# Experts of a mixture layer: TensorE takes the products of a weight block's high part first and waits for its low part only behind them

## The chip, the core and the metric

The kernel runs on one core of one Trainium2 chip. The metric is the device time of one execution in microseconds. Three runs of the kernel before gave 1818.94, 1822.58 and 1826.84 us, so the median is 1822.58 us.

## The reference

One inference step of a two-layer backbone in float32, for 128 context tokens and 256 latent tokens of width 1024. Layer 0 is attention and retention followed by a dense SwiGLU; layer 1 is attention followed by a top-2-of-8 expert SwiGLU. The change touches the experts alone:

```
def _swiglu(h, w_gu, w_down):
    g, u = jnp.split(h @ w_gu, 2, axis=-1)
    return (jax.nn.silu(g) * u) @ w_down

for e in range(N_EXPERTS):           # 8 experts, D_FF_EXPERT = 2816
    out = out + comb[..., e:e + 1] * _swiglu(h, w_gu[e], w_down[e])
```

Each expert has 1024 x 5632 gate and up weights and 2816 x 1024 down weights, all float32.

## The kernel before

**Precision.** A float32 product is made of three products in the faster float32r type. Both operands are split into a high part (the value rounded to float32r) and a low part (the value minus the high part), and TensorE sums high x high, high x low and low x high in one PSUM bank. The helper mm3 (lines 534, 535 and 536) issues these three matmuls in the order: left high with weights high, left high with weights low, left low with weights high. The left operand (eT or eF, the expert's tokens) is what TensorE loads as its stationary operand; the weights are what it streams, 512 columns at a time. Every matmul has a weight load of its own, so an operand used twice in a row is loaded twice.

**Blocks.** An expert's weights come in 66 blocks of 128 partitions x 1024 floats (512 KB). Blocks 0 to 43 are gate and up: six stages of 512 columns (the last of 256), in each stage the gate blocks and then the up blocks, four of each (two in the last stage). Blocks 44 to 65 are down. A block of 512 columns holds two rows of products, so six matmuls; a block of the short stage holds four rows of 256 columns, so twelve matmuls; a down block holds two halves of 512 columns, each into a PSUM bank of its own, so six matmuls.

**Who does what to a block.** SyncE (SP) loads block b into one of 11 raw buffers (rawb, rawx; lines 672 and 677) as soon as TensorE has finished block b - 11. ScalarE (ACT) makes the high part, moe_hi at line 503: it waits until the block has landed and until TensorE has finished block b - 3, since there are only three buffers of whi and wlo. VectorE (DVE) makes the low part, moe_lo at line 507, as soon as the high part is there (semaphore hi_done). TensorE waits for the low part (semaphore lo_done, line 1221 in begin) ahead of the block's first matmul, and tells that the block is done (semaphore pe_used) behind its last one. So one block goes through four engines, and a buffer comes free only at TensorE's end.

**What else the engines do in an expert**, in the order in which each engine's program has it. ScalarE: the silu of a stage's gate once TensorE has finished one block of the up half (lines 1675 and 1676), the high part of the turned activations (1667 and 1669), the copy of the last expert's result (yr, 1641). VectorE: the gate times up product (2161 and 2162) and the low part of the turned activations (2167). TensorE: at the start of some blocks four transposes of the activations (turn, line 1207), or of the next expert's tokens (turn_rows, 1182), ahead of its wait for the block. GpSimd moves the token rows in and out over its own queue.

**Two bodies.** Each expert's program exists twice. An expert with more than 128 tokens takes the body with `more` set: its overflow tokens go through extra float32 matmuls on the raw weights (lines 1244 and 1262), so TensorE works longer on each block. The others take the body without. A third path (extra, from line 1267) is for over 160 tokens.

The functions that the change touches are expert, with begin inside it, and the helper mm3 that expert no longer calls.

Of the kernel before, what the change touches and what calls it, by code (L numbers as in the profile page):

```python
# [17 lines left out]
KD = D // P  # L18
# [32 lines left out]
DB = FF // P  # L51
EB = GB + DB
# [11 lines left out]
B_MOE = B_OUT1 + 2 * SB  # L64
# [93 lines left out]
def build(nc, a, outs):  # L158
# [9 lines left out]
    with ExitStack() as ctx:  # L168
        def sem(name):
            return ctx.enter_context(nc.semaphore(name))  # L170
# [3 lines left out]
        def sb(name, shape, dt=F32, at=None):  # L174

            n = 4 * int(np.prod(shape[1:]))
            n = (n + 31) // 32 * 32
            o = top[0] if at is None else at
            h = nc.alloc_sbuf_tensor_at(name, shape, dt, offset=o)
            if at is None:  # L180
                top[0] = o + n
            return h
# [7 lines left out]
        whi = sb("whi", [P, HL, BLK], F32R)  # L190
        wlo = sb("wlo", [P, HL, BLK], F32R)
        eT_hi = sb("eT_hi", [P, KD, P], F32R, at=top[0])
        hT_hi = sb("hT_hi", [P, KD, T * P], F32R)
        eT_lo = sb("eT_lo", [P, KD, P], F32R, at=top[0])
# [28 lines left out]
        eF_hi = sb("eF_hi", [P, DB, P], F32R)  # L223
        eF_lo = sb("eF_lo", [P, DB, P], F32R)
# [90 lines left out]
        ps = ctx.enter_context(nc.psum_tensor("ps", [P, 8, 512], F32))  # L315

        def cst(name):
            o, n = CONSTS[name]
            base = CONSTS["ropec"][0]
            return keep[:, o:o + n] if o < base else more[:, o - base:o - base + n]  # L320
# [7 lines left out]
        hi_done = sem("hi_done")  # L328
# [158 lines left out]
        def moe_raw(j):  # L487

            return rawb[:, j % RM, :] if j % RM < RAW else rawx[:, j % RM - RAW, :]

        def moe_slot(i):

            return (B_MOE + i) % HL

        def moe_cols(buf, j, n):
            return buf[:, moe_slot(j), :].rearrange("p (k n) -> p k n", n=n)
# [35 lines left out]
        def mm3(out, l_hi, l_lo, r_hi, r_lo, start, stop):  # L532

            nc.tensor.matmul(out, l_hi, r_hi, start=start, stop=False)  # L534
            nc.tensor.matmul(out, l_hi, r_lo, start=False, stop=False)  # L535
            return nc.tensor.matmul(out, l_lo, r_hi, start=False, stop=stop)  # L536
# [280 lines left out]
        def _(pe):  # L817
# [353 lines left out]
            def gather_all(part):  # L1171

                for k in range(3 * part, min(3 * part + 3, KD)):
                    for m in range(T):
                        mm = nc.tensor.matmul(ps[:, GATHER_BANK[part], (k % 3) * CAP:(k % 3 + 1) * CAP],
                                              h[:, m, k * P:(k + 1) * P], oh[:, m, :], start=(m == 0), stop=(m == T - 1))
                return mm

            def turn_rows(half):

                for c in range(4):
                    mm = nc.tensor.transpose(ps[:, 6 + half, c * P:(c + 1) * P],
                                             xr[:, (4 * half + c) * P:(4 * half + c + 1) * P], ident)
                return mm

            def turn_over():

                for k in range(KD):
                    mm = nc.tensor.transpose(ps[:, 3, 2 * P + k * OV:2 * P + (k + 1) * OV], xro[:, k * P:(k + 1) * P],
                                             ident[0:OV, 0:OV])  # L1190
                return mm

            def expert(e, more):

                if more and e:
                    pe.wait_ge(xro_in, 16 * e)
                    turn_over().then_inc(go_ps, 1)
                else:
                    pe.sem_inc(go_ps, 1)
                pe.wait_ge(ga_lo, e * 2 + 2)  # L1200

                def turn(s):
                    pe.wait_ge(e_gu, e * NS + (s + 1))
                    if s >= 2:
                        pe.wait_ge(e_flo, e * NS + (s - 1))
                    for c in range(WIDTH[s] // P):
                        mm = nc.tensor.transpose(ps[:, 6 + s % 2, c * P:(c + 1) * P], eg[:, c * P:(c + 1) * P], ident)  # L1207
                    if more:
                        if s:
                            pe.wait_ge(e_fhi, e * NS + s)  # L1210
                        mm = nc.tensor.transpose(ps[:, 3, P:2 * P], og[:, :], ident)
                    mm.then_inc(e_ft, 1)

                def begin(b):
                    if b in GATHER and e + 1 < E:
                        pe.wait_ge(e_flo, e * NS + NS)
                        pe.wait_ge(xr_in, 16 * (e + 1))
                        turn_rows(GATHER[b]).then_inc(ga_ps, 1)
                    if b in EXPERT_TURN:
                        turn(EXPERT_TURN[b])  # L1220
                    pe.wait_ge(lo_done, e * EB + (B_MOE + b + 1 + RAW))

                for s, g, j0, nb, o, n in FF_PH:
                    rows = BLK // n
                    for i in range(nb):
                        b = j0 + i
                        begin(b)
                        for kk in range(rows):
                            k = i * rows + kk
                            if k == 0 and s:  # L1230
                                pe.wait_ge(e_gu if g else e_sg, e * NS + s)
                            mm = mm3(ps[:, g, 0:n], eT_hi[:, k, :], eT_lo[:, k, :], moe_cols(whi, b, n)[:, kk, :],
                                     moe_cols(wlo, b, n)[:, kk, :], k == 0, k == KD - 1)
                        if more:
                            if b == 0:
                                pe.wait_ge(go_ev, e + 1)
                                pe.wait_ge(yo_ev, e + 1)
                            if g and s and not i:
                                pe.wait_ge(e_fhi, e * NS + s)
                            for kk in range(rows):  # L1240
                                k = i * rows + kk
                                for q in range(GROUPS[n]):
                                    c = kk * n + q * P
                                    mm = nc.tensor.matmul(ps[q * OV:(q + 1) * OV, 2 + g, 0:P], oT[:, k, :],  # L1244
                                                          moe_raw(b)[:, c:c + P], start=(k == 0), stop=(k == KD - 1))
                        mm.then_inc(pe_used, 1)
                for j in range(DB):
                    b = GB + j
                    begin(b)
                    if j == 0:  # L1250
                        pe.wait_ge(e_sg, e * NS + NS)
                        if e:
                            pe.wait_ge(y_ev, e)
                    if j % 4 == 0:
                        pe.wait_ge(e_flo, e * NS + (j // 4 + 1))
                    w_hi, w_lo = (moe_cols(w, b, 512) for w in (whi, wlo))
                    for half in range(2):
                        mm = mm3(ps[:, 4 + half, :], eF_hi[:, j, :], eF_lo[:, j, :], w_hi[:, half, :], w_lo[:, half, :],
                                 j == 0, j == DB - 1)
                    if more:  # L1260
                        for q in range(4):
                            mm = nc.tensor.matmul(ps[q * OV:(q + 1) * OV, 2, 0:2 * P], oF[:, j, :],  # L1262
                                                  moe_raw(b)[:, q * 2 * P:(q + 1) * 2 * P], start=(j == 0),
                                                  stop=(j == DB - 1))
                    mm.then_inc(pe_used, 1)
# [73 lines left out]
            for rnd in range(2):  # L1339
                for g in range(4):  # L1340
                    k = 4 * rnd + g
                    pe.wait_ge(nv0, KD * 3 + k + 1)
                    pe.wait_ge(nv1, KD * 3 + k + 1)
                    mm = nc.tensor.matmul(ps[32 * g:32 * (g + 1), 4, 0:T * P], wr[:, k, :], vT[:, k, :], start=(rnd == 0),
                                          stop=(rnd == 1))
# [11 lines left out]
            for t in range(T):  # L1357
                mm = nc.tensor.matmul(ps[:, 5, t * E:(t + 1) * E], lgT[:, t * P:(t + 1) * P], cst("fold"), start=True, stop=True)
# [5 lines left out]
            for t in range(T):  # L1364
                for m in range(t + 1):
                    mm = nc.tensor.matmul(ps[:, 5, (8 + t) * E:(9 + t) * E], cst("before") if m == t else cst("ones"),
                                          msk[:, m, :], start=(m == 0), stop=(m == t))
            for m in range(T):
                mm = nc.tensor.matmul(ps[:, 5, 12 * E:13 * E], cst("ones"), msk[:, m, :], start=(m == 0), stop=(m == T - 1))
# [8 lines left out]
            for part in range(3):  # L1378
                mm = gather_all(part)
# [983 lines left out]
```

## Time and profile before

| what | value |
|---|---|
| median of three runs | 1822.58 us (1818.94 to 1826.84) |
| span of the profiled execution, first to last instruction | 1823.2 us |
| TensorE matmuls busy in the span | 1679.7 us (92%) |
| VectorE, ScalarE busy | 1109.7 us (61%), 979.6 us (54%) |
| mean granted TensorE clock | 0.962 |
| experts, from their first matmul to the last | 878.37 to 1778.01 us |

The profile is of one execution. The page gives no other time for that execution than its span. A matmul's record starts when it starts, but its end is modelled and overlaps the next one, so the time that one matmul takes from the engine is read from one start to the next and not from its duration. "Idle before" names what ended the idle time in front of an instruction. A row of windows gives the stretch and its length, then the busy time and (x) the number of instructions of PE, PEld, DVE, ACT and POOL, then the granted TensorE clock, the DMA engines' busy share and their GB/s. The share can read over 1.

### The profile page before, as it was taken

What the parts mean: (1) busy time and instruction counts of PE and PEld (TensorE: products, weight loads), DVE (VectorE), ACT (ScalarE), POOL (GpSimd) and SP (SyncE); (2) the same over time, 40 slices, a digit from 0 to 9 for tenths busy, and PEclk for the clock granted to TensorE, in tenths of its full rate; (3) what the DMA queues carried; (4) which work ended last, traced back from release to release, by engine and by line L of the source; (5) the groups of instructions that cost most, each with busy time, mean ns of one, the idle gap of its engine ahead of it and who ended that gap; (6) DMA issues with size and microseconds to landing.
All of it is one profiled execution on the core that took longest, in us unless ns stands there. A gap on an engine that the chain in (4) does not pass through costs nothing.

```text
span 1823.2 us, 26716 instructions
## 1 busy us (share of the span) xinstructions
PE 1679.7 (92%) x10020; PEld 1270.2 (70%) x10021; DVE 1109.7 (61%) x1373; ACT 979.6 (54%) x1395; POOL 145.5 (8%) x222
## 2 busy tenths in 40 slices
PE   4999898999998998997999999999999999999990
PEld 2678477888886785566666567578777777778770
DVE  2234754344334434843566466589888889888883
ACT  3443444333322434644455455587777787788771
POOL 3000003000000502500200000000000000000002
PEclk8999899999999999998999999999999999999995
DMA  9763547743433545813677787799999999999973
GB/s 327 245 209 124 185 131 253 263 127 116 127 116 104 163 127 167 261 70 139 236 242 225 235 240 227 247 347 349 381 342 383 344 377 356 364 365 349 362 267 119
DMA packets 190687, 438.12 MB, mean 240 GB/s; under 512 B 15472, under 2 KB 34992, under 8 KB 190560
## 3 DMA queue, kind: packets, MB, share of 16 engines
q1 hardware_dynamic: 176640, 394.31, 63.7%
q0 software_dynamic: 13920, 42.03, 6.9%
q8 instruction: 90, 1.47, 0.3%
q14 instruction: 37, 0.30, 0.0%
HBM read 411.19 MB, written 25.11 MB: 239 GB/s over the span
## 4 chain that ended last, share of the span: by engine, by line
PE 80%; DVE 7%; ACT 5%; DMA 4%; issue 3%; POOL 0%; SPq 0%; DVEq 0%; ACTq 0%; POOLq 0%
PE ps L534 23%; PE ps L535 21%; PE ps L536 21%; PE ps L1244 3%; DVE wlo L507 3%; ACT whi L503 2%; DMA rawb<-in_mod_w 2%; PE ps L833 2%; PE ps L871 1%; PE ps L1262 1%; PE ps L1207 1%; DMA rawb<-in_ev_w_in 1%; PE ps L858 1%; DVE a_neg L1991 1%; PE ps L975 1%
## 5 line engine op out<-in xcount | busy, mean ns | idle before, releaser
L507 DVE TENSOR_TENSOR wlo<-rawb,whi 128x1024 fp32r<-128x1024 f32 x288 | 349.9, 1224 | 113.4 <-ACT whi L503 109.1
L503 ACT ACTIVATE whi<-rawb 128x1024 fp32r<-128x1024 f32 x288 | 303.4, 1061 | 132.6 <-PE ps L536 56.7
L484 DVE TENSOR_TENSOR wlo<-rawb,whi 128x1024 fp32r<-128x1024 f32 x128 | 158.0, 1235 | 306.9 <-ACT whi L479 306.0
L507 DVE TENSOR_TENSOR wlo<-rawx,whi 128x1024 fp32r<-128x1024 f32 x240 | 291.3, 1224 | 84.0 <-ACT whi L503 80.4
L534 PE MATMUL ps<-whi,eT_hi 128*128 128x512 f32 (+1 forms) x768 | 307.3, 400 | 13.7 <-DVE wlo L507 10.2
L503 ACT ACTIVATE whi<-rawx 128x1024 fp32r<-128x1024 f32 x240 | 252.8, 1061 | 109.6 <-PE ps L536 51.2
L479 ACT ACTIVATE whi<-rawb 128x1024 fp32r<-128x1024 f32 x128 | 135.6, 1060 | 322.1 <-PE ps L536 266.2
L535 PE MATMUL ps<-wlo,eT_hi 128*128 128x512 f32 (+1 forms) x768 | 288.6, 376 | 0.0
L536 PE MATMUL ps<-whi,eT_lo 128*128 128x512 f32 (+1 forms) x768 | 287.6, 374 | 0.0
L534 PE MATMUL ps<-whi,hT_hi 128*128 128x512 f32 (+1 forms) x672 | 260.4, 388 | 10.8 <-DVE hT_lo L1853 10.2
L535 PE MATMUL ps<-wlo,hT_hi 128*128 128x512 f32 (+1 forms) x672 | 255.5, 380 | 0.0
L536 PE MATMUL ps<-whi,hT_lo 128*128 128x512 f32 (+1 forms) x672 | 255.5, 380 | 0.0
L534 PEld LDWEIGHTS ps<-whi,eT_hi 128*128 128x128 f32 x768 | 145.1, 189 | 77.3 <-DVE wlo L507 38.8
L536 PEld LDWEIGHTS ps<-whi,eT_lo 128*128 128x128 f32 x768 | 145.4, 189 | 27.5
L535 PEld LDWEIGHTS ps<-wlo,eT_hi 128*128 128x128 f32 x768 | 145.8, 190 | 18.4
L534 PEld LDWEIGHTS ps<-whi,hT_hi 128*128 128x128 f32 x672 | 127.4, 190 | 42.0 <-issue 18.5
L534 PE MATMUL ps<-whi,eF_hi 128*128 128x512 f32 x352 | 146.4, 416 | 0.2
L536 PEld LDWEIGHTS ps<-whi,hT_lo 128*128 128x128 f32 x672 | 127.2, 189 | 24.2
L535 PEld LDWEIGHTS ps<-wlo,hT_hi 128*128 128x128 f32 x672 | 127.5, 190 | 22.7
L535 PE MATMUL ps<-wlo,eF_hi 128*128 128x512 f32 x352 | 139.3, 396 | 0.0
L536 PE MATMUL ps<-whi,eF_lo 128*128 128x512 f32 x352 | 139.2, 395 | 0.0
L534 PEld LDWEIGHTS ps<-whi,eF_hi 128*128 128x128 f32 x352 | 66.1, 188 | 37.8 <-issue 13.6
(297 smaller groups left out, 1864.8 us busy)
## 6 DMA issues: line engine op xcount, KB each, us to landing
rawb<-in_od_moe_w_gu SPq DMA_DIRECT2D x192, 512.0 KB, 6.2
rawx<-in_od_moe_w_gu SPq DMA_DIRECT2D x160, 512.0 KB, 6.1
rawb<-in_mod_w SPq DMA_DIRECT2D x96, 512.0 KB, 5.6
rawb<-in_od_moe_w_down SPq DMA_DIRECT2D x96, 512.0 KB, 4.9
rawx<-in_od_moe_w_down SPq DMA_DIRECT2D x80, 512.0 KB, 5.2
rawb<-in_ev_ffn_w_gu SPq DMA_DIRECT2D x44, 512.0 KB, 3.8
rawb<-in_od_w_qkv SPq DMA_DIRECT2D x24, 512.0 KB, 3.8
rawb<-in_ev_w_in SPq DMA_DIRECT2D x22, 512.0 KB, 4.9
```

Source lines behind the costliest of these rows:

```text
L479: nc.scalar.activation(whi[:, r, :], rawb[:, s, :], ACT.Copy).then_inc(hi_done, 1)
L484: nc.vector.tensor_tensor(wlo[:, r, :], rawb[:, s, :], whi[:, r, :].bitcast(F32), ALU.subtract).then_inc(lo_done, 1)
L503: nc.scalar.activation(whi[:, moe_slot(i), :], moe_raw(j), ACT.Copy).then_inc(hi_done, 1)
L507: nc.vector.tensor_tensor(wlo[:, moe_slot(i), :], moe_raw(i % EB), whi[:, moe_slot(i), :].bitcast(F32), ALU.subtract).then_inc(lo_done, 1)
L534: nc.tensor.matmul(out, l_hi, r_hi, start=start, stop=False)
L535: nc.tensor.matmul(out, l_hi, r_lo, start=False, stop=False)
L536: return nc.tensor.matmul(out, l_lo, r_hi, start=False, stop=stop)
L833: mm = nc.tensor.matmul(ps[32 * g:32 * (g + 1), bank, 0:2 * P], cs[:, k, :], raw[:, 2 * P * g:2 * P * (g + 1)], start=(k == 0), stop=(k == ...
L858: mm = nc.tensor.matmul(ps[:, gate_bank(gi, p), 2 * P * c:2 * P * (c + 1)], ident[:, 32 * g + kind:32 * g + kind + 1].to_broadcast([P, P]) ...
L871: mm = nc.tensor.matmul(out, x[:, t, k * P:(k + 1) * P], dgx[:, t, :], start=True, stop=True)
L975: nc.tensor.matmul(ps[:, u, 0:hi - lo], qT[r, i % 2, t * P:(t + 1) * P], kT[r, sl, lo:hi], start=True, stop=True).then_inc(at_s, 1)
L1244: mm = nc.tensor.matmul(ps[q * OV:(q + 1) * OV, 2 + g, 0:P], oT[:, k, :], moe_raw(b)[:, c:c + P], start=(k == 0), stop=(k == KD - 1))
```

## The change

In the body of every expert, the wait ahead of a block is for the high part instead of the low part. TensorE then does all products that read the high weights (left high, then left low, for each row or half), then waits for the low part, then does all products that read the low weights.

```diff
                     if b in EXPERT_TURN:
                         turn(EXPERT_TURN[b])
+                    pe.wait_ge(hi_done, e * EB + (B_MOE + b + 1))
+
+                def low_part(b):
                     pe.wait_ge(lo_done, e * EB + (B_MOE + b + 1 + RAW))
...
-                            mm = mm3(ps[:, g, 0:n], eT_hi[:, k, :], eT_lo[:, k, :], moe_cols(whi, b, n)[:, kk, :],
-                                     moe_cols(wlo, b, n)[:, kk, :], k == 0, k == KD - 1)
+                            w_hi = moe_cols(whi, b, n)[:, kk, :]
+                            nc.tensor.matmul(ps[:, g, 0:n], eT_hi[:, k, :], w_hi, start=(k == 0), stop=False)
+                            nc.tensor.matmul(ps[:, g, 0:n], eT_lo[:, k, :], w_hi, start=False, stop=False)
+                        low_part(b)
+                        for kk in range(rows):
+                            k = i * rows + kk
+                            mm = nc.tensor.matmul(ps[:, g, 0:n], eT_hi[:, k, :], moe_cols(wlo, b, n)[:, kk, :],
+                                                  start=False, stop=(k == KD - 1))
...
                     for half in range(2):
-                        mm = mm3(ps[:, 4 + half, :], eF_hi[:, j, :], eF_lo[:, j, :], w_hi[:, half, :], w_lo[:, half, :],
-                                 j == 0, j == DB - 1)
+                        y = ps[:, 4 + half, :]
+                        nc.tensor.matmul(y, eF_hi[:, j, :], w_hi[:, half, :], start=(j == 0), stop=False)
+                        nc.tensor.matmul(y, eF_lo[:, j, :], w_hi[:, half, :], start=False, stop=False)
+                    low_part(b)
+                    for half in range(2):
+                        mm = nc.tensor.matmul(ps[:, 4 + half, :], eF_hi[:, j, :], w_lo[:, half, :], start=False,
+                                              stop=(j == DB - 1))
```

The number of matmuls and of weight loads stays as it was. The third path (extra) stays as it was.

## Rows read from the trace of the kernel before

**Rows 1.** The page's busy times and the span in 40 slices.

```profile
PE 1679.7 (92%) x10020; PEld 1270.2 (70%) x10021; DVE 1109.7 (61%) x1373; ACT 979.6 (54%) x1395; POOL 145.5 (8%) x222
...
PEclk8999899999999999998999999999999999999995
DMA  9763547743433545813677787799999999999973
```

**Rows 2.** Windows of experts 0, 2 and 4: engines' busy us, clock, DMA.

```profile
878.37:1030.23 151.86, 149.42 (x1345) 97.23 (x1345) 91.81 (x98) 80.31 (x97) 11.05 (x9) 1.00 0.80 257
...
1183.18:1282.40 99.22, 97.64 (x451) 77.09 (x451) 86.56 (x86) 77.52 (x93) 3.57 (x7) 1.00 0.98 349
...
1381.61:1481.04 99.43, 97.69 (x451) 76.89 (x451) 88.12 (x87) 79.02 (x95) 3.57 (x7) 1.00 1.01 364
```

**Rows 3.** Waits, 1183 to 1778 us (experts 2 to 7): us, times, longest.

```profile
ACT whi L503 <- PE ps L536: 107.9, 269, 1.5
...
PEld ps L534 <- DVE wlo L507: 42.7, 103, 0.8
...
PE ps L534 <- DVE wlo L507: 10.2, 35, 0.3
```

**Rows 4.** The same view for 878 to 1183 us, experts 0 and 1.

```profile
PEld ps L534 <- DVE wlo L507: 3.4, 13, 0.4
```

**Rows 5.** Timeline of TensorE, expert 4: end of block 12 to start of 15.

```profile
1400.99 0.39 PE L536 MATMUL ps<-whi,eT_lo 128*128 128x512 f32 x1
...
1401.21 0.39 PE L534 MATMUL ps<-whi,eT_hi 128*128 128x512 f32 x1
...
1402.35 0.39 PE L536 MATMUL ps<-whi,eT_lo 128*128 128x512 f32 x1
1402.49 0.19 PEld L534 LDWEIGHTS ps<-whi,eT_hi 128*128 128x128 f32 x1 [0.18 <-DVE wlo L507]
1402.58 0.41 PE L534 MATMUL ps<-whi,eT_hi 128*128 128x512 f32 x1
...
1403.75 0.39 PE L536 MATMUL ps<-whi,eT_lo 128*128 128x512 f32 x1
...
1404.44 0.50 PE L534 MATMUL ps<-whi,eT_hi 128*128 128x512 f32 x1 [0.30 <-DVE wlo L507]
1404.77 0.40 PE L535 MATMUL ps<-wlo,eT_hi 128*128 128x512 f32 x1
```

**Rows 6.** Timeline of ScalarE and VectorE there; x2 is blocks 15 and 16.

```profile
1401.41 0.60 ACT L1675 ACTIVATE eg<-ps 128x512 f32<-128x512 f32 x1 [0.24 <-PE ps L536]
...
1401.91 0.27 ACT L1676 ACTIVATE og<-ps 128x128 f32<-128x128 f32 x1
1402.06 2.01 ACT L503 ACTIVATE whi<-rawb 128x1024 fp32r<-128x1024 f32 x2
...
1403.16 2.36 DVE L507 TENSOR_TENSOR wlo<-rawb,whi 128x1024 fp32r<-128x1024 f32 x2 [0.73 <-ACT whi L503]
```

**Rows 7.** Timeline of TensorE, expert 4: down block 44 and the start of 45.

```profile
1448.89 0.40 PE L536 MATMUL ps<-whi,eF_lo 128*128 128x512 f32 x1
1449.13 0.40 PE L534 MATMUL ps<-whi,eF_hi 128*128 128x512 f32 x1
...
1449.59 0.39 PE L536 MATMUL ps<-whi,eF_lo 128*128 128x512 f32 x1
1450.01 0.50 PE L534 MATMUL ps<-whi,eF_hi 128*128 128x512 f32 x1
```

**Rows 8.** Windows: two stretches of expert 4's gate and up blocks.

```profile
1395.00:1415.00 20.00, 19.70 (x90) 15.46 (x89) 17.91 (x19) 16.20 (x22) 0.00 (x0) 1.00 1.05 385
...
1384.00:1434.00 50.00, 48.58 (x212) 37.32 (x211) 44.27 (x45) 40.17 (x49) 3.01 (x6) 1.00 1.03 370
```

**Rows 9.** SyncE's waits; line 672's loads to landing; 1183 to 1778 us.

```profile
SPq L672 <- PE ps L536: 222.1, 253, 2.7
...
DMA to landing us min/median/max: 4.3/6.5/10.1
```

## The prediction

> **What bounds the kernel now.** I read the 40 slices first, then windows by expert, then the waits, then the timeline of one stretch.
>
> The slices show TensorE busy in 92% of the span, and the DMA engines near full in the last third, where the experts are [rows 1]. The clock is granted in full in both light experts shown and in expert 0, so nothing is to be got from the clock there [rows 2]. By windows the experts fall in two kinds. Two heavy ones, experts 0 and 1, have over 128 tokens and run the overflow matmuls: 151.9 us for the first, at a DMA share of 0.80. The six others are light: 99.2 and 99.4 us for the two shown, at a DMA share of about 1 [rows 2]. The change touches all eight, and the two kinds answer differently.
>
> In the light experts TensorE waits for one thing only: the low part of a weight block. 35 waits stand before a matmul and 103 before a weight load [rows 3]. In the heavy ones that view has no such wait of a matmul at all, and 13 short ones of a weight load, 3.4 us together [rows 4]: there the conversions run ahead.
>
> The timeline shows how a stall arises. Steady matmuls start every 0.228 us: block 13 starts at 1401.21, block 14 six matmuls later at 1402.58 [rows 5]. Then ScalarE does the silu of the gate (0.60 and 0.27 us), which its program has ahead of block 15's high part. So that one starts at 1402.06 and is there just before 1403.16, where VectorE takes it up; the low part is there at 1404.44, when TensorE's weight load starts [rows 5, 6]. TensorE had started the last matmul of block 14 at 1403.75 and could have gone on at 1403.98. ScalarE itself had waited for TensorE to free a buffer [rows 3]: it is a loop of TensorE, ScalarE, VectorE, and each turn of it that carries extra work is late.
>
> **The change part by part.**
>
> What a long stall costs: from 1403.75 to 1404.44 is 0.69 us where 0.23 is usual, 0.46 lost, and the next start comes 0.33 later instead of 0.23, 0.10 more. That is 0.56 us [rows 5]. The view has 35 such waits with a mean of 0.29 us, which is what the wait in this stall shows too (0.30) [rows 3, 5]: 35 x 0.56 = 19.6 us. Shorter stalls stand at the first down blocks, where the short stage's silu and its gate product come in between: block 45 starts 0.42 after the matmul ahead of it, 0.19 lost, and with the same 0.10 behind it 0.29 [rows 7]. I count two of these per light expert, blocks 45 and 46, 12 x 0.28 = 3.4 us. Sum 23.0 us, 3.8 per light expert. The other waits of weight loads I cost at nothing: at 1402.49 a load came 0.18 us late and its matmul still started 0.23 after the one before [rows 5]. They can't hold much more: 103 waits less 0.18 us each leave 42.7 - 18.5 = 24.2 us [rows 3], and with all 3.4 us of the heavy experts [rows 4] 27.6 us at most.
>
> Does the change take all of it away? With it, block 15 needs its high part at 1403.98; it is there at 1403.16, 0.82 us early. Four matmuls on the high part take 4 x 0.228 = 0.91 us, so the low part is needed at 1404.89 and is there at 1404.44, 0.45 us early [rows 5, 6]. In the short stage eight matmuls come first, half as wide. The down stalls are smaller, so their margin is larger. What is late next would be VectorE or ScalarE by load: 88.1 and 79.0 us busy in expert 4 [rows 2] against 99.4 - 3.8 = 95.6 us, 92% and 83%. They fit.
>
> The added wait: one more per block, 528 in all. Behind the mid-block wait stand the block's low products and then the next block's transposes; ScalarE's third block on and SyncE's eleventh block on wait for its end through pe_used. A wait already satisfied costs nothing at a block's start: 1400.99 to 1401.21 is 0.22 us [rows 5]. A wait that holds costs 0.10 behind it. Bounds 0 and 528 x 0.10 = 53 us; I take 0, since the low part is early by 0.45 us at the worst kind of place.
>
> The new order in a down block changes PSUM bank three times instead of once. A change of bank shows 0.24 us (1448.89 to 1449.13) where 1449.13 to 1449.59 has two intervals of 0.23 [rows 7]. Bounds 0 and 22 x 8 x 2 x 0.01 = 3.5 us; I take 0, since 0.01 is the view's rounding. No gain can come of it. Matmuls and weight loads stay the same in number. The heavy experts gain nothing: no matmul waits there.
>
> What the faster TensorE triggers: SyncE issues a load when TensorE ends a block, and waits for nothing else [rows 9], so loads come faster too. Expert 4 moves 364 GB/s x 99.43 us = 36.2 MB [rows 2]. At the best sustained rate shown, 385 GB/s over 20 us, that takes 94.0 us; at the 370 of 50 us with GpSimd's transfers among them, 97.8 us [rows 8]. TensorE wants it in 95.6. There is a reserve: a block's load is issued ten blocks before its matmuls, 10 x 1.50 = 15.0 us, lands in 6.5 us in the median and 10.1 at worst [rows 9], and ScalarE starts 2.4 us ahead of TensorE (1402.06 to 1404.44) [rows 5, 6]. So 6.1 us are spare in the median and 2.5 at worst; ten blocks of 1.45 us take off 0.5, and a queue nearer to full lands later. Bounds for what this gives back: 0 and 97.8 - 95.6 = 2.2 us per expert. I take 1 us, the middle, in experts 3 to 7, 5 us. Expert 2 follows a heavy one with the queue at 0.80 [rows 2] and pays nothing.
>
> The Trainium skill's page "DMA: Bandwidth & Descriptors" (section "Where 436 GB/s comes from") says that for transfers from HBM the HBM side binds at about 358 GB/s per core; its section "Measured" has 425 for a core whose neighbour is idle. By the first figure the light experts are at their end already and the sum is 1822.6 us; by the second the DMA takes nothing back. The trace lies between them: 385 GB/s stand over 20 us [rows 8].
>
> **Sum.** 23.0 - 5 = 18 us off the profiled execution, 1823.2 to 1805.2 us of span. The median of the runs lies 0.6 us below that span; the page gives no other time of that execution. So 1804.6 us.
>
> **Rivals.**
>
> *The DMA queue becomes the bound.* For it: a share of 1.0 in the light experts, landings up to 10.1 us [rows 2, 9]. Against it: SyncE and ScalarE wait for TensorE and not the other way round [rows 3, 9]. At 370 GB/s each of five experts takes 97.8 instead of 99.2 us and expert 2 gains its 3.8: 1.4 x 5 + 3.8 = 10.8, 1811.8 us.
>
> *The DMA queue is the bound already*, at the 364 GB/s that expert 4 draws [rows 2], and TensorE's stalls only fill time in which the next block would be missing: 1822.6 us. Against it: 385 GB/s over 20 us [rows 8], and a median reserve of 6.1 us. This is what the page's 358 GB/s would make of it.
>
> *The wait inside the block costs a restart even when it is satisfied* (slower). Place: between the high and the low products of all 528 blocks, heavy experts too. Price: the 0.10 us seen behind a wait that held. 528 x 0.10 = 53, less 23: 1852 us. It decides from 23 / 528 = 0.044 us per block. Against it: the 0.22 us at the block's start [rows 5].
>
> *The wait only moves to the high part*, so that the change doesn't do what it says: 1822.6 us. Against it: the high part was 0.82 us early at a typical stall.
>
> *The gain is larger*, because the weight loads' other waits cost something as well: below 1795 us, the 42.7 us of rows 3 as the far end.
>
> **How the numbers follow.** Forecast 0.66 (its own range 1797 to 1811), DMA queue at 370 GB/s 0.13, DMA queue full already 0.07, restart 0.06, wait moved 0.03, larger gain 0.05. The range of 1795 to 1816 goes from the upper bound of the stalls (1822.6 - 27.6) past the 370 GB/s case, with some 4 us for how roughly that rate is known; it leaves out the full queue, the restart and the moved wait, 0.16, and most of the larger gain. A measurement of this kernel can tell about 0.5%, 9.1 us, from no change. Faster by more than that (under 1813.5): the forecast, the larger gain and 0.05 of the 370 GB/s case, which lies close to that line, 0.76. Within it: the rest of that case, the full queue and the moved wait, 0.18. Slower: 0.06.
>
> **What the profile of the changed kernel would show.** Right: the light experts take about 96 us each; the waits of a matmul for wlo are gone or down to a few; the starts inside a block stay at 0.23 us; ScalarE shows a few waits for DMA, and loads land later than 6.5 us in the median. DMA case: ScalarE's waits for rawb and rawx stand among the first, experts at 98 us. Restart: 0.33 instead of 0.23 us ahead of each block's first low product. Moved wait: weight loads wait for whi in the same places. The prediction is wrong if the heavy experts change by over 1 us, or if the stalls are gone and the light experts still take over 98 us.

## The result and the profile after

The changed kernel takes 1793.38 us (median of four runs, 1789.38 to 1796.98), the kernel before 1822.01 us beside it. The ratio is 0.983, with a 95% interval of 0.981 to 0.985: about 28.6 us less, where 18 had been forecast.

Windows by expert of the changed kernel, for experts 0, 2 and 4, with columns as in [rows 2]:

```profile
874.56:1025.44 150.88, 149.16 (x1344) 96.81 (x1345) 91.68 (x98) 80.36 (x97) 11.06 (x9) 1.00 0.80 257
...
1175.57:1270.00 94.43, 94.43 (x450) 78.58 (x451) 85.19 (x86) 77.55 (x93) 3.57 (x7) 1.00 1.01 368
...
1364.35:1458.70 94.35, 94.35 (x452) 78.49 (x450) 86.66 (x87) 79.03 (x95) 3.57 (x7) 1.00 1.04 381
```

A light expert takes 94.35 us instead of 99.23 (both the median of experts 3 to 6), and its matmul busy time is equal to its length: TensorE has no gap left that this view can show. Six light experts at 4.88 us less make 29.3 us, close to the 28.6 us between the medians. In expert 4 the DMA draws 381 GB/s where it drew 364.

The waits from 1175 to 1741 us (experts 2 to 7), which answer to [rows 3]; each row has total us, times and the longest:

```profile
ACT whi L503 <- PE ps L1272: 41.9, 128, 0.6
ACT whi L503 <- PE ps L1241: 36.9, 116, 1.5
...
PEld ps L1236 <- issue: 2.1, 1, 2.1
PE ps L1236 <- ACT whi L503: 1.6, 1, 1.6
```

The 35 waits of a matmul and 103 of a weight load for the low part are gone; one wait for a high part is left, at the first light expert's entry. No row of ScalarE waiting for DMA stands in the view; the prediction had looked for a few.

The timeline of the place that [rows 5, 6] show, blocks 14 to 16 of expert 4; each row has start, length, engine, line and what it works on:

```profile
1382.70 0.60 ACT L1689 ACTIVATE eg<-ps 128x512 f32<-128x512 f32 x1 [0.24 <-PE ps L1241]
1383.20 0.27 ACT L1690 ACTIVATE og<-ps 128x128 f32<-128x128 f32 x1
1383.35 2.01 ACT L503 ACTIVATE whi<-rawb 128x1024 fp32r<-128x1024 f32 x2
...
1384.45 2.36 DVE L507 TENSOR_TENSOR wlo<-rawb,whi 128x1024 fp32r<-128x1024 f32 x2 [0.72 <-ACT whi L503]
...
1384.77 0.62 PE L1241 MATMUL ps<-wlo,eT_hi 128*128 128x512 f32 x2
1385.22 0.39 PE L1236 MATMUL ps<-whi,eT_hi 128*128 128x512 f32 x1
...
1386.13 0.62 PE L1241 MATMUL ps<-wlo,eT_hi 128*128 128x512 f32 x2
1386.58 0.39 PE L1236 MATMUL ps<-whi,eT_hi 128*128 128x512 f32 x1
```

ScalarE is as late with block 15 as before: silu first, then the high part from 1383.35. The first row of matmuls on wlo is block 14's, and block 15 follows it at 1385.22 without a gap. Its low part is made by about 1385.67 (1384.45 and 1.22 us), 0.46 us ahead of the matmul that reads it at 1386.13. The 0.45 us of the prediction is this margin.

The span of this profile is 1787.6 us, 35.6 less than that of before. 29.4 of it lie in the light experts, 3.8 in the heavy ones and 3.8 ahead of the experts, with 1.3 given back in the tail behind them. The last three are not of the change, as the last experiment shows.

### The profile page after: what moved, and what is told of

Read it like the earlier page. It is cut to its first block, busy times and chain, and to the rows that moved or that the text cites. A ratio compares the mean times of both kernels' runs of the same rounds, so it can differ in the third digit from the quotient of the medians.

```text
span 1787.6 us, 26716 instructions
## 1 busy us (share of the span) xinstructions
PE 1654.3 (93%) x10020; PEld 1273.0 (71%) x10021; DVE 1101.1 (62%) x1373; ACT 980.1 (55%) x1395; POOL 145.2 (8%) x222
## 4 chain that ended last, share of the span: by engine, by line
PE 88%; DVE 5%; DMA 3%; ACT 2%; issue 1%; POOL 1%; DVEq 0%; ACTq 0%; POOLq 0%
PE ps L534 10%; PE ps L1236 10%; PE ps L536 10%; PE ps L535 10%; PE ps L1237 9%; PE ps L1241 9%; PE ps L1268 5%; PE ps L1269 5%; PE ps L1272 5%; PE ps L1253 3%; PE ps L833 2%; PE ps L1276 1%; PE ps L871 1%; PE ps L1207 1%; DMA rawb<-in_ev_w_in 1%
## 5 line engine op out<-in xcount | busy, mean ns | idle before, releaser
L503 ACT ACTIVATE whi<-rawx 128x1024 fp32r<-128x1024 f32 x240 | 252.8, 1061 | 95.6 <-PE ps L1253 34.4
L1236 PE MATMUL ps<-whi,eT_hi 128*128 128x512 f32 (+1 forms) x768 | 293.8, 388 | 3.4 <-DVE eT_lo L2316 1.8
L1237 PE MATMUL ps<-whi,eT_lo 128*128 128x512 f32 (+1 forms) x768 | 282.3, 373 | 0.0
L1241 PE MATMUL ps<-wlo,eT_hi 128*128 128x512 f32 (+1 forms) x768 | 218.3, 372 | 0.0
L1241 PEld LDWEIGHTS ps<-wlo,eT_hi 128*128 128x128 f32 x768 | 137.8, 188 | 26.2
L1272 PE MATMUL ps<-wlo,eF_hi 128*128 128x512 f32 x352 | 110.7, 396 | 0.0
```

What stands on the lines that cost most here:

```text
L503: nc.scalar.activation(whi[:, moe_slot(i), :], moe_raw(j), ACT.Copy).then_inc(hi_done, 1)
L1236: nc.tensor.matmul(ps[:, g, 0:n], eT_hi[:, k, :], w_hi, start=(k == 0), stop=False)
L1237: nc.tensor.matmul(ps[:, g, 0:n], eT_lo[:, k, :], w_hi, start=False, stop=False)
L1241: mm = nc.tensor.matmul(ps[:, g, 0:n], eT_hi[:, k, :], moe_cols(wlo, b, n)[:, kk, :], start=False, stop=(k == KD - 1))
L1272: mm = nc.tensor.matmul(ps[:, 4 + half, :], eF_hi[:, j, :], w_lo[:, half, :], start=False, stop=(j == DB - 1))
```

## The experiments

The wait theory: all that is gained is TensorE's waiting for the low part in the light experts. Its rivals: the order of the products gives something itself (more came than was counted in stalls); a wait inside a block costs a restart; the DMA is at its limit. Light-expert times below are medians of experts 3 to 6 in the profile. The new order with one wait, the doubled silu and the repeat of the changed kernel ran once each, and only parts of their profiles are read.

### The new order without the new wait

In the kernel after, the low part is waited for ahead of the block again:

```diff
                     pe.wait_ge(hi_done, e * EB + (B_MOE + b + 1))
+                    low_part(b)
...
-                        low_part(b)
                         for kk in range(rows):
```

(and the same in the down blocks).

> The new order of the products, with the wait for the low part put back ahead of the block. Wait theory (all that was gained is TensorE's waits for the low part; the order costs and gives nothing): as the kernel before, 1822 us, ratio 1.000, light experts at 99.2 us, 35 or so waits of a matmul for wlo. Order theory (part of the gain is the order itself, which would be why 28.6 us came where 23 us of stalls were counted): 5 to 6 us less, ratio 0.997, light experts at 98.2 us.

Measured: ratio 1.0014, interval 1.0002 to 1.0026; 99.6 us per light expert. So the order gives nothing. It seemed to cost 0.4 us, but this kernel has two waits in a row ahead of each block, so a second one took the wait for the high part out:

> As order_only, with the wait for the high part taken out again (the low part is made from it, so one wait says both). If the 0.4 us per light expert that order_only took more than the kernel before came from two waits in a row ahead of a block: light experts at 99.2 us. If it came from the order: 99.6 us as there.

Measured: 99.21 us per light expert, against 99.23 before. The windows of experts 3 and 4:

```profile
1282.21:1381.39 99.18, 97.43 (x452) 76.87 (x451) 88.19 (x87) 78.93 (x95) 3.59 (x7) 1.00 1.00 363
1381.39:1480.77 99.38, 97.62 (x451) 76.82 (x451) 88.09 (x87) 79.05 (x95) 3.58 (x7) 1.00 1.01 363
```

The order is free here, three changes of PSUM bank per down block included: a down block that nothing holds up takes 1.40 us in either order. The order theory falls, and the gain goes with the place of the wait. The 0.4 us was the second wait: with it a long stall lost 0.69 instead of 0.63 us.

### The old order with the wait one matmul later

```diff
+                            nc.tensor.matmul(ps[:, g, 0:n], eT_hi[:, k, :], w_hi, start=(k == 0), stop=False)
+                            if kk == 0:
+                                low_part(b)
+                            nc.tensor.matmul(ps[:, g, 0:n], eT_hi[:, k, :], w_lo, start=False, stop=False)
+                            mm = nc.tensor.matmul(ps[:, g, 0:n], eT_lo[:, k, :], w_hi, start=False, stop=(k == KD - 1))
```

(and the same in the down blocks; the wait for the high part stands ahead of each block.)

> The old order of the products, with the wait for the low part behind the block's first product instead of ahead of it. Wait theory: every stall shrinks by one matmul, 0.23 us; six long ones per light expert save 0.23 each, the short ones (under 0.23) go: 1.4 + 0.9 = 2.3 us per light expert, 96.9 us each, 14 us in all, ratio 0.992. Order theory: 1 us per expert less than that, 98 us each, ratio 0.995.

Measured: ratio 0.9942, interval 0.9924 to 0.9960; 97.6 us per light expert. Between the two expectations, so the timeline has to tell. Block 15 of expert 4:

```profile
1396.79 0.39 PE L1240 MATMUL ps<-whi,eT_lo 128*128 128x512 f32 x1
1397.02 0.39 PE L1236 MATMUL ps<-whi,eT_hi 128*128 128x512 f32 x1
1397.52 0.50 PE L1239 MATMUL ps<-wlo,eT_hi 128*128 128x512 f32 x1
1397.86 0.40 PE L1240 MATMUL ps<-whi,eT_lo 128*128 128x512 f32 x1
```

The block starts on time (0.23 behind the last), and the stall stands inside it: 0.50 to the second start, where 0.69 stood between two blocks [rows 5]. The wait was moved by one matmul and shrank from 0.46 to 0.27. The 0.10 behind it stayed (1397.52 to 1397.86), and so did a loss of 0.10 in each of blocks 10, 18, 26 and 34, which the expectation had let go.

### The two halves of the change

In one kernel the down blocks keep the old order and wait, in the other the gate and up blocks.

> The change in the gate and up blocks alone; down blocks as before. Wait theory: the stalls ahead of blocks 4, 7, 15, 23, 31, 39 and behind the transposes go, those ahead of the down blocks 45 to 47 stay (0.55 us per light expert): 94.9 us each, 26 us in all, ratio 0.986.

Measured: ratio 0.9857, interval 0.9835 to 0.9879; 94.96 us per light expert, as expected.

> The change in the down blocks alone. Wait theory: 0.55 us per light expert, 98.7 us each, 3.3 us in all, ratio 0.998. If the three changes of PSUM bank per down block cost 0.01 us each, the light experts' down blocks take 1.42 instead of 1.40 us and the gain is eaten up: ratio 1.000.

Measured: ratio 0.9993, interval 0.9978 to 1.0008; 99.03 us per light expert: 0.2 us less, not 0.55. The late down blocks were on time (they are two per expert, 45 and 46; the loss of the second runs up to the start of 47), but this kernel too has two waits in a row ahead of each gate and up block, and lost 0.34 us there. By time alone this run says nothing.

### One more wait inside each block

```diff
+                            if kk == rows - 1:
+                                low_part(b)
                             mm = nc.tensor.matmul(ps[:, g, 0:n], eT_hi[:, k, :], moe_cols(wlo, b, n)[:, kk, :],
```

(and the same in the down blocks.)

> The kernel after with one more wait for the low part inside each block, ahead of the last row's (or half's) low product, where it is satisfied already. If a satisfied wait inside a block is free: as after, light experts at 94.35 us, ratio 0.983. Restart theory (0.10 us per block though satisfied): 528 x 0.10 = 53 us more, light experts at 101 us, ratio 1.012.

Measured: ratio 0.986, interval 0.982 to 0.990; 94.35 us per light expert, to the hundredth what it is in the changed kernel. A satisfied wait inside a block cost nothing, and the rival that ended slower falls.

### Another cure for the same stalls

In the kernel before, ScalarE makes the next block's high part ahead of the silu:

```diff
                     if b in G_END:
                         s, n = G_END[b], WIDTH[G_END[b]]
+                        conv(e * EB + b + 1 + HL)
                         act.wait_ge(pe_used, B_MOE + e * EB + b + 1 + HL)
```

> The kernel before, with one thing changed: ScalarE makes the next block's high part ahead of the silu instead of behind it. If the silu's place is what makes five of the long stalls: those go, 5 x 0.63 = 3.1 us per light expert, 96.1 us each, 19 us in all, ratio 0.990; the stall ahead of block 4 (the copy of the last expert's result) stays. If the stalls come from VectorE's own load: no change, 99.2 us.

Measured: ratio 0.9971, interval 0.9951 to 0.9992; 98.35 us per light expert, 0.9 less instead of 3.1. A miss. The 0.50 us ahead of blocks 15, 23, 31 and 39 fell below 0.05, but blocks 8 to 10, 16 to 18, 24 to 26 and 32 to 34 each took 0.13 to 0.24 us longer than in the changed kernel, and block 44 started 0.4 us late. The timeline at block 10 of expert 4:

```profile
1394.86 0.39 PE L535 MATMUL ps<-wlo,eT_hi 128*128 128x512 f32 x1
1395.09 0.39 PE L536 MATMUL ps<-whi,eT_lo 128*128 128x512 f32 x1
1395.50 0.50 PE L534 MATMUL ps<-whi,eT_hi 128*128 128x512 f32 x1
1395.84 0.39 PE L535 MATMUL ps<-wlo,eT_hi 128*128 128x512 f32 x1
```

0.41 us from start to start, where block 10 of the kernel before took 0.22. In this profile VectorE makes the gate product from 1393.44 and only then block 10's low part, from 1394.23 to 1395.45, right before TensorE goes on. So neither expectation holds alone: moving the silu freed the blocks that it had held up, and the low parts came late at other blocks. TensorE still lost 4.0 us per light expert to late starts, where it had lost 4.9. No third place for the silu was tried.

### How much room the loop has now

In the kernel after, each stage's silu is done twice, once into a buffer that nobody reads:

```diff
+                        nc.scalar.activation(waste[:, 0:n], ps[:, 0, 0:n], ACT.Silu)
                         nc.scalar.activation(eg[:, 0:n], ps[:, 0, 0:n], ACT.Silu)
```

> The kernel after, with ScalarE doing the silu of each gate stage twice (once into a buffer that nobody reads): 0.5 us more ahead of the high parts of blocks 7, 15, 23, 31, 39. In after block 15's low part is there some 0.4 us ahead of the matmul that reads it. If that margin is what the change gave the loop: 0.1 to 0.15 us of waiting and 0.1 behind it at five blocks, 1.2 us per light expert, 95.5 us. If the loop had no room left: 0.5 at each of five blocks, 2.5 to 3 us, 97 us or more. If it had more room: 94.35.

Measured: 95.82 us per light expert. Block 15 of expert 4:

```profile
1397.02 0.39 PE L1238 MATMUL ps<-whi,eT_hi 128*128 128x512 f32 x1
...
1397.70 0.39 PE L1239 MATMUL ps<-whi,eT_lo 128*128 128x512 f32 x1
1398.01 0.73 PE L1243 MATMUL ps<-wlo,eT_hi 128*128 128x512 f32 x2
1398.58 0.39 PE L1238 MATMUL ps<-whi,eT_hi 128*128 128x512 f32 x1
```

0.31 us instead of 0.23 ahead of the first low product, and 0.57 instead of 0.45 for the two of them: 0.20 lost for 0.5 us of more work. So the margin is real and under half a microsecond at these places. (The expectation had 1.2 us per expert; 1.5 came: 0.20 at each of the five blocks, and most of the rest in blocks 10, 18, 26 and 34.)

### How near the DMA is to its limit

SyncE allowed three blocks less ahead, as with 8 raw buffers:

```diff
-                        sp.wait_ge(pe_used, e * EB + (B_MOE + HL + j0 + i + 1 - RM))
+                        sp.wait_ge(pe_used, e * EB + (B_MOE + HL + j0 + i + 4 - RM))
```

(and the same for the down blocks.)

> The kernel after, with SyncE allowed to run three blocks less ahead, as with 8 raw buffers instead of 11. Where the DMA has room (wait theory): 94.4 to 96 us per light expert, with waits of ScalarE for DMA behind GpSimd's transfers alone, ratio 0.983 to 0.988. Where the queue is at its limit and the reserve carries it (the forecast's step of 1 us per expert): 97 to 98 us, waits for DMA all along, ratio 0.990 or more.

Measured: ratio 0.986, interval 0.983 to 0.990; 95.6 us per light expert. Its waits of ScalarE, 1185 to 1758 us:

```profile
ACT whi L503 <- DMA rawx<-in_od_moe_w_gu: 21.2, 42, 2.0
ACT whi L503 <- DMA rawb<-in_od_moe_w_gu: 7.8, 19, 1.5
```

The reserve now runs out in places. Blocks 9 and 10 take most of the loss (0.7 and 0.5 us longer in the median), some microseconds behind GpSimd's transfers: in expert 4 these are issued from 1379.55 on, and block 10 starts at 1389.74, 0.6 us late. That they are the cause is likely, but no run takes them away. Experts 3 to 6 take 94.99, 95.52, 96.96 and 95.66 us, so the three buffers are worth 0.6 to 2.6 us per expert, 1.2 in the median.

Then the low parts were left out: VectorE's conversion and the product that reads them. This kernel does less work, so its whole time says nothing of the change; it is read for the pace of the loads alone.

> Leaves out the low part of the experts' weights: VectorE's conversion and TensorE's third product of each row or half. TensorE then needs some 65 us per light expert and ScalarE 79, so that the loads set the pace: a light expert's time is the DMA queue's own floor. At 385 GB/s for 36 MB: 93.5 us (just under after's 94.35, queue nearly full). At 370 GB/s (the forecast's other bound): 97 us. A floor of 90 us or less would mean that the DMA had 4 us per expert to spare.

Measured: 1716.73 us. Windows from ScalarE's first high part of one light expert to the next:

```profile
1303.90:1395.71 91.81, 78.76 (x311) 50.69 (x311) 10.21 (x20) 77.28 (x96) 3.58 (x7) 0.98 1.05 391
1395.71:1487.56 91.85, 78.90 (x311) 50.68 (x311) 10.21 (x20) 77.42 (x96) 3.58 (x7) 0.98 1.05 391
1487.56:1579.27 91.71, 78.30 (x311) 49.28 (x311) 10.21 (x20) 77.39 (x95) 3.04 (x6) 1.00 1.05 391
```

And its waits of ScalarE, 1190 to 1700 us:

```profile
ACT whi L503 <- DMA rawx<-in_od_moe_w_gu: 29.4, 61, 2.2
ACT whi L503 <- DMA rawb<-in_od_moe_w_gu: 19.7, 69, 0.5
...
ACT whi L503 <- DMA rawx<-in_od_moe_w_down: 12.4, 53, 1.0
ACT whi L503 <- DMA rawb<-in_od_moe_w_down: 11.6, 26, 2.0
```

Here the loads do set the pace, all along: 91.8 us per light expert at 391 GB/s. That is the DMA's floor in this kernel, GpSimd's transfers included, and the changed kernel's 94.35 us keep 2.5 us off it.

### The kernel after once more

> The kernel after once more, for the spread of a profile's parts from run to run. Light experts at 94.35 us again; heavy experts anywhere from 150 to 154 us, as they were in the runs so far whatever the kernel; the first expert's start between 874 and 883 us.

Measured: 1802.39 us in a single run, span 1800.6. Experts 0, 1 and 4:

```profile
883.82:1036.34 152.52, 149.52 (x1344) 97.17 (x1345) 91.78 (x98) 80.35 (x97) 11.06 (x9) 0.99 0.80 257
1036.34:1188.97 152.63, 150.84 (x1338) 97.76 (x1337) 89.25 (x86) 80.03 (x96) 3.59 (x7) 0.98 0.75 233
...
1377.74:1472.09 94.35, 94.35 (x451) 78.49 (x450) 86.64 (x87) 79.04 (x95) 3.58 (x7) 1.00 1.03 379
```

The light experts repeat to 0.01 us. The heavy ones do not: two executions of one and the same kernel differ by 4.1 us there, and by 9.3 us ahead of them (883.8 us against 874.6). The tail behind the experts took 45.1 to 46.6 us over all the profiles, whatever the kernel.

The prediction said that it is wrong if the heavy experts change by over 1 us, and the first two profiles differ by 1.0 and 2.8 us there. Expert 1 in the kernel before and in the changed kernel:

```profile
1030.23:1183.18 152.95, 151.27 (x1338) 98.21 (x1337) 89.18 (x86) 79.98 (x96) 3.57 (x7) 0.98 0.76 234
```

```profile
1025.44:1175.57 150.13, 148.53 (x1338) 96.27 (x1337) 89.22 (x87) 80.01 (x96) 3.57 (x7) 1.00 0.77 240
```

From block start to block start the two kernels' heavy experts differ by more than 0.1 us at three places alone. Blocks 0 and 1 of expert 1 took 1.7 and 1.0 us longer in the kernel before, where the granted clock was 0.50 from 1030.23 to 1034.50 (in the changed kernel it was 1.00 from 1025.44 to 1029.49). The other 1.0 us lies between the start of expert 0's last block and expert 1, where TensorE stood idle for 2.44 us instead of 1.71 and its transposes took 0.90 us instead of 0.61. The repeat of the changed kernel shows the same: a clock of 0.61 over the first 6.66 us of expert 1, and an idle of 2.99 us ahead of it. So this is the clock and the entry of an expert, and not the change; every other block of the heavy experts takes the same time in both kernels within 0.1 us, as forecast.

## Why the prediction was wrong in size

Where the gain comes from was as forecast: the stalls of the light experts, and those alone; the high part early enough; the low part 0.45 us early; nothing in the heavy experts; no price for the order, the added wait or the banks. Two terms of the sum were mis-sized, both towards a smaller gain, and the measured 1793.4 us lies just below the range's 1795. Of the 11.3 us between the 18 forecast and the 29.3 that the light experts gained, 5 are the DMA's term, about 3.2 are long stalls that cost more than they were priced at, and about 3.2 are late weight loads that were priced at nothing.

**The sum of the stalls: 23.0 us forecast, 29.3 measured.** From block start to block start, before less after, a light expert saved 4.88 us:

| where | forecast per light expert | measured |
|---|---|---|
| the long stalls, ahead of blocks 4, 7, 15, 23, 31, 39 | 3.27 (35 x 0.56 over six) | 3.80 (0.61 to 0.65 each; 0.09 at block 4 is a late weight load of block 3) |
| ahead of the down blocks 45 and 46 | 0.57 | 0.55 |
| in blocks 10, 18, 26, 34 | 0 | 0.41 |
| single late starts of 0.01 to 0.02 us | 0 | 0.12 |

The first row: I had read the stall from two intervals (0.46 and 0.10), but those behind it were longer than 0.228 too. Block 14 to block 16 of the kernel before took 1402.58 to 1405.93, 3.35 us, where two blocks take 2.72. The third row is the step that failed outright, "the other waits of weight loads I cost at nothing". It rested on one load, 0.18 us late at 1402.49, and on the interval ahead of its matmul [rows 5]. The interval behind that matmul was left out. The next start is this one:

```profile
1402.83 0.40 PE L535 MATMUL ps<-wlo,eT_hi 128*128 128x512 f32 x1
```

That is 0.25 us behind 1402.58, so even this load cost 0.02. One that is 0.24 us late costs more, and no wait of a matmul shows it. Block 10 of expert 4 in the kernel before:

```profile
1396.33 0.39 PE L536 MATMUL ps<-whi,eT_lo 128*128 128x512 f32 x1
1396.54 0.19 PEld L534 LDWEIGHTS ps<-whi,eT_hi 128*128 128x128 f32 x1 [0.24 <-DVE wlo L507]
...
1396.55 0.48 PE L534 MATMUL ps<-whi,eT_hi 128*128 128x512 f32 x1
...
1396.87 0.39 PE L535 MATMUL ps<-wlo,eT_hi 128*128 128x512 f32 x1
```

The matmul's record starts 0.22 us after the one before, as if nothing had happened; the loss stands in the next interval, 0.32 instead of 0.23. And the bound of 24.2 to 27.6 us from the 103 waits took 0.18 us off each as hidden, which was too much. In the long stall of block 15 the load waited 0.72 us and 0.63 were lost, so 0.09 were hidden; at block 10 it waited 0.24 and about 0.09 were lost, so 0.15 were. The gain of 29.3 us lies above that bound.

**What the DMA gives back: 5 us forecast, nothing measured.** I took 1 us per expert, the middle between nothing (385 GB/s) and 2.2 us (370 GB/s). The floor is 91.8 us at 391 GB/s (the run without low parts), below TensorE's own 94.35. The step that failed was to take the 370 GB/s over 50 us [rows 8] for what the queue can do; it was what the kernel asked of it, with TensorE's stalls in it. The landings did get later (7.8 us in the median instead of 6.5), and the reserve covered them: in the changed kernel's waits ScalarE waits for no load.

Of the prediction's two figures from the Trainium skill's page "DMA: Bandwidth & Descriptors", the one in the section "Where 436 GB/s comes from" has the HBM side bind at about 358 GB/s. The run without low parts holds 391 GB/s over 92 us three times in a row, so on this core, in this kernel, that figure binds nothing. The Trainium skill's other figure there, 425 GB/s in the section "Measured", is for a core whose neighbour is idle. By it the DMA takes nothing back, and that is what came; no stretch shown here reaches 425.

Of the rivals, both forms of the DMA queue as the bound fall with that run, the restart inside a block with the doubled wait, and the wait moved to the high part with the list of waits. What came was the one given least but one, 0.05: a larger gain. Its reason, that the weight loads' other waits cost something as well, holds, but it carries only about 3.2 of the 11.3 us.

## What to carry to other kernels

When an operand is made in two steps, let the consumer start on the first step's result; the time it spends there is margin for the second step. Here the changed order itself cost nothing (99.21 us per light expert against 99.23). Put a number on a stall from block start to block start over several blocks, not from the wait alone, since a weight load that was 0.24 us late showed its cost only in the interval behind its matmul. For what a DMA queue can do, don't read its rate where the consumer stalls; take work away from the consumer and read it there.

## What the runs showed of the hardware that was not expected

Two waits in a row ahead of a block, though the first is long satisfied, make a stall 0.06 us longer than one (0.69 instead of 0.63), 0.4 us per light expert; why stays open. A satisfied wait inside a block cost nothing (94.35 us with and without it).

At the entry of the first light expert TensorE ran at the lower clock for some microseconds in four of the experiments' profiles, whatever they changed, as it did at the entry of expert 1 in the kernel before. In the run with the down blocks alone (windows, columns as in [rows 2]):

```profile
1179.60:1184.00 4.40, 1.63 (x6) 1.23 (x7) 1.31 (x2) 2.26 (x3) 0.34 (x1) 1.00 0.50 168
1184.00:1186.00 2.00, 1.96 (x7) 1.58 (x7) 0.00 (x0) 0.00 (x0) 2.00 (x5) 0.73 0.81 314
1186.00:1188.40 2.40, 2.40 (x8) 1.84 (x7) 1.18 (x1) 1.06 (x1) 0.68 (x2) 0.51 0.61 153
```

TensorE stood idle for 2.4 us, did six matmuls, stood idle for another 2.7, and soon after the granted clock fell to 0.51, the 1.2 GHz level, with matmuls 0.43 us apart instead of 0.23. That expert took 102.96 us instead of 99.0. Not all of the 3.9 us is the clock's, as the second idle stands inside the expert. In the profiles with the gate and up blocks alone and with the doubled wait, which have no second idle, the same expert fell to the lower clock too and took 96.62 instead of 94.96 and 96.05 instead of 94.35, 1.7 us more. So one such entry is worth 1.7 to 3.9 of the 28.6 us that the whole change brings; a profile with such an entry in it is read by its other experts.
